# First convolution taps and carried-token copies on ScalarE, low parts behind the first block on VectorE, in an eight-core hybrid encoder block

## The chip, the cores and the metric

The kernel runs on all 8 cores of one Trainium2 chip as one program. Each core holds 256 of the 2048 tokens as its own output rows. The metric is the device time of the slowest core, in microseconds, as the median of several runs. A profile is of one execution; its rows are given for one core at a time.

TensorE (PE in the rows; its weight load is PEld), VectorE (DVE), ScalarE (ACT), GpSimd (POOL) and SyncE (SP, which only issues DMAs here) each run one list of instructions in order, and wait for each other by semaphores.

## The reference

One encoder block: a modulated RMS norm, one input projection that feeds four retention heads and four gated-delta heads (with a causal convolution of width 4 on their q, k and v), an output projection, a second modulated norm, a squared-ReLU MLP, and a final norm. All is float32.

```python
D_MODEL, SEQ, CHUNK, CONV_WIDTH, D_FF = 1024, 2048, 64, 4, 4096   # 4 + 4 heads of 128

def causal_depthwise_conv(x, w):
    return lax.conv_general_dilated(
        x, w[:, None, :], window_strides=(1,), padding=[(CONV_WIDTH - 1, 0)],
        dimension_numbers=("NWC", "WIO", "NWC"), feature_group_count=ch)

def token_mix(proj, positions, conv_w, a_log, dt_bias, ret_norm_w, gdn_norm_w):
    ...
    ro = from_chunks(retention_chunkwise(to_chunks(rq), to_chunks(rk), to_chunks(rv)))
    ...
    qkv = jax.nn.silu(causal_depthwise_conv(jnp.concatenate([gq, gk, gv], axis=-1), conv_w))
    gq, gk, gv = jnp.split(qkv, [GDN_QK_W, 2 * GDN_QK_W], axis=-1)
    ...
    go = from_chunks(gated_delta_rule_chunked(to_chunks(gq), to_chunks(gk), to_chunks(gv), g_c, beta_c))
    ...
    return jnp.concatenate([ret_out, gdn_out], axis=-1)

def reference(...):
    mod = jax.nn.silu(c) @ ada_w[l] + ada_b[l]
    shift_a, scale_a, gate_a, shift_m, scale_m, gate_m = jnp.split(mod, N_MOD, axis=-1)
    h = modulate(rmsnorm(x, norm_mix_w[l]), shift_a, scale_a)
    proj = h @ w_in[l]
    mixed = token_mix(proj, positions, ...)
    x = x + gate_a[:, None, :] * (mixed @ w_out[l])
    h = modulate(rmsnorm(x, norm_mlp_w[l]), shift_m, scale_m)
    x = x + gate_m[:, None, :] * (jnp.square(jax.nn.relu(h @ w_ff1[l])) @ w_ff2[l])
    return rmsnorm(x, norm_final_w)
```

## The kernel before

**Numbers in two parts.** Every large product is made of three fp32r matmuls per step: high weight by high activation (L559), high by low (L560), low by high (L561). The high part of a value is a ScalarE copy to fp32r, the low part a subtraction of the high part from the value. For the weights, a tile is 1024 x 512 in two halves of four steps; each half tile has its high parts made on ScalarE (`hi`, L897) and its low parts on VectorE (`lo`, L1657) or GpSimd (`lo`, L1864), three half tiles ahead of their use (`LEAD`). `LO_DVE` says which engine makes a low part: before the change VectorE has every odd half tile from number 128 on and GpSimd all others that are not fetched. Numbers 0 to 31 belong to the first block of tokens; in blocks 2 to 4 (32 to 127) both parts are fetched from memory, where the first block has saved them.

**Stages.** The key side of all tokens runs on every core in 4 blocks of 512 tokens. A unit is one head pair of one block; 16 units make 16 windows, and three more windows (own tokens' projections, retention output, delta output) follow: `WALK` = 19 windows of 24 slots each. In window w TensorE runs the four projection tiles of unit w (delta key GK, delta value GV, retention key RK, retention value RV) spread over the slots; `unit_*` solves the triangular system of unit w-1 (a fold of rows by L1411 and L1413, transposes L1422, products L573 and L578), `whole_*` closes unit w-2 and `chain_*` takes unit w-3 through its eight dependent state steps: k by state on TensorE (L712), r on VectorE (L1469), a product L715, z on ScalarE (L1087), the update's product L718 and the state update on VectorE (L1477). The fourth window of each block ends with the next block's modulated input, whose high parts ScalarE makes (L983) and whose low parts (`h_low`) VectorE makes for odd columns (L1275) and GpSimd for even ones (L1873). Behind the walk come the output projection, the second norm (`h2_low`: L1848 on VectorE, L1969 on GpSimd) and the MLP, 64 tiles of 256 columns.

**Convolution.** ScalarE evacuates the tiles GK and GV from PSUM into `pg` (L915, 512 new tokens behind 3 carried ones) in slots 5 and 11. VectorE then copies the 3 carried tokens of the block before from `hist` to the front of `pg` (L1361), the last three new ones back into `hist` (L1363), multiplies tap 0 (L1343) and adds taps 1 to 3 (L1346): slots 10, 11, 13, 14 for the key and 16, 18, 19, 20 for the value. A tanh on ScalarE and one VectorE instruction (L1353) close the silu.

**What sets the order.** Nothing is planned by a scheduler. Each engine's list is written as loops over windows and slots, and an engine that waits at its next instruction holds back everything behind it.

## Time and profile before

| | us |
|---|---|
| median of 3 runs | 1020.04 (1019.37 to 1021.48) |
| the profiled execution | 1028.47 |
| its span on the slowest core | 1026.7 |
| spans of the 8 cores | 1012.4 to 1026.7 |
| mean granted TensorE clock of the cores | 0.952 to 0.979 |
| busy on the slowest core: TensorE, VectorE, ScalarE, GpSimd | 951.9, 679.8, 524.6, 250.7 |

About 1.8 us of the profiled execution lie around its span. Cores 0 and 1 have the longest spans at the lowest clock. The rows below are of core 3, which has the shortest span and the highest clock; the walk of windows is the same on every core. An engine's idle time before an instruction stands in brackets behind the row, with what ended it.

### The profile page before, as it was taken

The page shows a single profiled execution, that of the slowest core. Times are in us where ns is not written, and L with a number is a line of the kernel's source. Part 1 is how long each engine was busy: PE and PEld are TensorE (multiplying, and loading weights), DVE is VectorE, ACT ScalarE, POOL GpSimd, SP SyncE. Part 2 cuts the span into 40 slices and gives each one's busy share as a digit, 9 for nine tenths or more (in the row PEclk, how much of TensorE's full clock was granted, in tenths as well). Part 3 has the DMA queues.
Part 4 walks back from the last instruction along what each step waited for, and adds up shares of the span by engine and source line. Part 5 has one row for each costly group of instructions (what it writes and reads, how often), then busy time and mean ns, then how long its engine had stood idle before and what let it go on. Part 6 is the DMA issues. An engine that isn't in the chain of part 4 may idle for free.

```text
span 1026.7 us, 17312 instructions; the slowest of 8 cores (1012.4 to 1026.7 us)
## 1 busy us (share of the span) xinstructions
PE 951.9 (93%) x6036; PEld 846.6 (82%) x6036; DVE 679.8 (66%) x1649; ACT 524.6 (51%) x1315; POOL 250.7 (24%) x202
## 2 busy tenths in 40 slices
PE   3897998999999999999999999988998899999997
PEld 3676877878888878788778888877998799999996
DVE  4856495876876786867677655767747455656664
ACT  3536647745456555545754544574334454555542
POOL 0334332200000120010030110132235343444441
PEclk9899899999999999999999999999877778999998
DMA  9996465767465557554556433122123345566562
GB/s 273 286 322 217 144 201 191 206 190 194 132 171 145 137 157 210 144 165 141 147 144 182 126 125 103 55 70 87 59 83 103 104 129 167 175 187 185 167 186 81
DMA packets 61255, 161.40 MB, mean 157 GB/s; under 512 B 5488, under 2 KB 6768, under 8 KB 60016
## 3 DMA queue, kind: packets, MB, share of 16 engines
q1 hardware_dynamic: 55840, 142.98, 46.1%
q10 hardware_dynamic: 5328, 17.30, 6.5%
q8 instruction: 49, 0.80, 0.3%
q14 instruction: 38, 0.31, 0.1%
HBM read 142.44 MB, written 17.83 MB: 156 GB/s over the span
## 4 chain that ended last, share of the span: by engine, by line
PE 67%; DVE 16%; ACT 7%; issue 6%; POOL 2%; DMA 1%; SPq 0%; DVEq 0%; ACTq 0%; POOLq 0%
PE acc L559 15%; PE acc L561 15%; PE acc L560 15%; PE pm L573 5%; PE pm L567 5%; PE pm L578 2%; POOL hT L1873 2%; DMA mixA<-in_ada_first 1%; ACT mixA L1008 1%; PE pm L715 1%; PE pm L712 1%; PE pm L718 1%; ACT mixB L1043 1%; DVE fold L1413 1%; PE pm L723 1%
## 5 line engine op out<-in xcount | busy, mean ns | idle before, releaser
L559 PE MATMUL acc<-hT,w 128*128 128x512 f32 (+2 forms) x960 | 363.4, 379 | 10.8 <-DVE hT L1275 3.1
L561 PE MATMUL acc<-hT,w 128*128 128x512 f32 (+2 forms) x960 | 337.5, 352 | 0.0
L560 PE MATMUL acc<-hT,w 128*128 128x512 f32 (+2 forms) x960 | 336.9, 351 | 0.0
L1864 POOL TENSOR_TENSOR w<-raw,w 128x512 fp32r<-128x512 f32 x120 | 160.9, 1346 | 257.6 <-ACT w L897 257.6
L559 PEld LDWEIGHTS acc<-hT,w 128*128 128x128 f32 x960 | 192.8, 201 | 29.1 <-issue 5.3
L561 PEld LDWEIGHTS acc<-hT,w 128*128 128x128 f32 x960 | 191.7, 200 | 23.0
L560 PEld LDWEIGHTS acc<-hT,w 128*128 128x128 f32 x960 | 193.2, 201 | 13.9 <-issue 0.7
L897 ACT ACTIVATE w<-raw 128x512 fp32r<-128x512 f32 x208 | 126.6, 625 | 37.0 <-DMA raw<-in_w_all 33.1
L1657 DVE TENSOR_TENSOR w<-raw,w 128x512 fp32r<-128x512 f32 x88 | 75.6, 859 | 22.2 <-ACT w L897 22.1
L573 PEld LDWEIGHTS pm<-compact,mixA 128*128 128x128 f32 x512 | 67.2, 195 | 13.2 <-DVE compact L1422 5.6
L1346 DVE SCALAR_TENSOR_TENSOR yc<-pg,para,yc 128x512 f32<-128x512 f32 x96 | 76.3, 795 | 0.4
L559 PE MATMUL acc<-hid,w 128*128 128x256 f32 x256 | 74.0, 289 | 0.0
L560 PE MATMUL acc<-hid,w 128*128 128x256 f32 x256 | 73.3, 286 | 0.0
L561 PE MATMUL acc<-hid,w 128*128 128x256 f32 x256 | 73.3, 286 | 0.0
L573 PE MATMUL pm<-compact,mixA 128*128 128x32 f32 x512 | 65.5, 272 | 4.5 <-DVE compact L1422 4.5
L1892 POOL TENSOR_TENSOR small<-small 128x4 f32<-128x4 f32 x16 | 16.1, 1007 | 218.8 <-DVE small L1375 218.8
L1477 DVE SCALAR_TENSOR_TENSOR states<-states,eg,pm 128x128 f32<-128x128 f32 x52 | 17.9, 344 | 69.6 <-PE pm L718 69.4
L1087 ACT ACTIVATE rz<-pm,small 128x128 f32<-128x128 f32 x56 | 21.0, 376 | 77.4 <-PE pm L715 77.0
L567 PE MATMUL pm<-mixA,X 128*128 128x128 f32 x384 | 52.7, 281 | 0.0
L567 PEld LDWEIGHTS pm<-mixA,X 128*128 128x128 f32 x384 | 49.6, 194 | 2.2
L559 PEld LDWEIGHTS acc<-hid,w 128*128 128x128 f32 x256 | 50.2, 196 | 0.3
L560 PEld LDWEIGHTS acc<-hid,w 128*128 128x128 f32 x256 | 50.3, 196 | 0.0
(261 smaller groups left out, 1614.5 us busy)
## 6 DMA issues: line engine op xcount, KB each, us to landing
raw<-in_w_all SPq DMA_DIRECT2D x104, 512.0 KB, 3.6
w<-w_split SPq DMA_DIRECT2D x96, 512.0 KB, 4.6
w_split<-w SPq DMA_DIRECT2D x32, 512.0 KB, 6.5
late<-in_ada_late ACTq DMA_DIRECT2D x30, 512.0 KB, 5.2
xb<-in_xT SPq DMA_DIRECT2D x8, 1024.0 KB, 8.8
mixA<-in_ada_first SPq DMA_DIRECT2D x12, 512.0 KB, 7.7
mixB<-in_ada_first SPq DMA_DIRECT2D x4, 512.0 KB, 11.7
late<-in_ada_late SPq DMA_DIRECT2D x2, 512.0 KB, 9.2
```

Source lines behind the costliest of these rows:

```text
L559: e.matmul(bank, whi, x[:, 0, :], start=first, stop=False)
L560: e.matmul(bank, whi, x[:, 1, :], start=False, stop=False)
L561: m = e.matmul(bank, wlo, x[:, 0, :], start=False, stop=last)
L567: m = e.matmul(sub(bank, t), sub(lhs, t), sub(rhs, t), start=True, stop=True)
L573: m = e.matmul(qsub(bank, t), sub(lhs, t), rhs[:, t, :], start=True, stop=True)
L578: m = e.transpose(sub(bank, t), sub(x, t), ident)
L897: e.activation(w2[:, 0, local % HALVES, :], raw[:, tile % NRAW, local % 2 * NT:(local % 2 + 1) * NT], ACT.Copy).then_inc(S["w_hi"], 1)
L1087: e.activation(z_of(n, t), fTR, ACT.Copy, scale=bnk(n)[:, t:t + 1]).then_inc(S["z_ready"], 1)
L1346: ins = e.scalar_tensor_tensor(out=y, in0=pg[:, i, j:j + NT], scalar=cw[:, j:j + 1], in1=y, op0=ALU.mult, op1=ALU.add)
L1657: e.tensor_tensor(w2[:, 1, local % HALVES, :], raw[:, tile % NRAW, local % 2 * NT:(local % 2 + 1) * NT], w2[:, 0, local % HALVES, :].bitca ...
L1864: e.tensor_tensor(w2[:, 1, local % HALVES, :], raw[:, tile % NRAW, local % 2 * NT:(local % 2 + 1) * NT], w2[:, 0, local % HALVES, :].bitca ...
L1873: e.tensor_tensor(hT[:, 1, j, :], xb[:, j, :], hT[:, 0, j, :].bitcast(F32), ALU.subtract).then_inc(S["h_lo_even"], 1)
```

## The change

1. All low parts of weights from half tile 128 on are made by VectorE (176 instead of 88); GpSimd keeps the 32 of the first block.
2. For the tiles GK and GV ScalarE copies the carried tokens in front, evacuates, multiplies tap 0 (a copy with a per-partition scale) and copies the new carried tokens out. VectorE keeps taps 1 to 3, one slot later than tap 0 was. A semaphore `first_tap` stands between them; the steps counted by `conv_steps` are three per half and not four.
3. `h_low` of blocks 2 to 4 runs on VectorE for all 8 columns; the first block's stays shared.
4. `h2_low` runs on VectorE for all 8 columns.
5. The gate weights' split on ScalarE moves from slot 6 to slot 3 of the first window. Two semaphores of the gates become one name.

TensorE's order is unchanged.

```diff
-LO_DVE = [local % 2 == 1 and local >= 8 * UNITS for local in range(2 * len(TILES))]
+LO_DVE = [local >= 8 * UNITS for local in range(2 * len(TILES))]
...
+            def tap(n, i):
+
+                if n == 0:
+                    e.wait_ge(S["silu_c"], 6)
+                e.wait_ge(S["y_v" if i else "y_k"], n)
+                e.wait_ge(S["proj_evac"], 4 * n + i + 1)
+                e.activation(yc[:, i, :], pg[:, i, 0:NT], ACT.Copy, scale=conv_w[:, n % HEADS, i, 0:1])
+                e.activation(hist[:, n % HEADS, i, :], pg[:, i, NT:NT + HIST], ACT.Copy).then_inc(S["first_tap"], 1)
...
                         if n:
-                            e.wait_ge(S["conv_steps"], 2 * TAPS * (n - 1) + TAPS * (i + 1))
+                            e.wait_ge(S["conv_steps"], 2 * HIST * (n - 1) + HIST * (i + 1))
+                        else:
+                            e.wait_ge(S["host_consts"], 3)
+                        e.activation(pg[:, i, 0:HIST], hist[:, n % HEADS, i, :], ACT.Copy)
                         dst = pg[:, i, HIST:HIST + NT]
...
                     e.activation(dst, bank, ACT.Copy).then_inc(S["proj_evac"], 1)
+                    if i in (GK, GV):
+                        tap(n, i)
                     return
...
-                    if w == 0 and s == 6:
+                    if w == 0 and s == 3:
                         e.wait_ge(S["wg_in"], 16)
...
                 e.tensor_tensor(hT[:, 1, j, :], xb[:, j, :], hT[:, 0, j, :].bitcast(F32), ALU.subtract).then_inc(
-                    S["h_lo_odd"], 1)
+                    H_LO[j % 2], 1)
...
                 for j in taps:
-                    if j == 0:
-                        ins = e.tensor_scalar(y, pg[:, i, 0:NT], cw[:, 0:1], None, ALU.mult)
+                    if j == 1:
+                        e.wait_ge(S["first_tap"], 2 * n + i + 1)
                     else:
-                        e.wait_ge(S["conv_steps"], 2 * TAPS * n + TAPS * i + j)
...
-                for i, at in ((0, (10, 11, 13, 14)), (1, (16, 18, 19, 20))):
-                    if s == at[0]:
-                        e.wait_ge(S["proj_evac"], 4 * n + i + 1)
-                        m = mark(e.tensor_scalar(pg[:, i, 0:HIST], hist[:, u, i, :], one, None, ALU.mult))
-                        after(m)
-                        m = mark(e.tensor_scalar(hist[:, u, i, :], pg[:, i, NT:NT + HIST], one, None, ALU.mult))
-                    conv(n, i, [j for j in range(TAPS) if at[j] == s])
+                for i, at in ((0, (11, 13, 14)), (1, (18, 19, 20))):
+                    conv(n, i, [j for j in range(1, TAPS) if at[j - 1] == s])
...
                 if u == 0 and 0 < b < NB:
-                    for j in range(KT // 2 + 1, KT, 2):
+                    for j in range(KT // 2, KT):
                         h_low(b, j)
...
                     if u == HEADS - 1 and b + 1 < NB and s == 23:
-                        for j in range(1, KT // 2, 2):
+                        for j in range(KT // 2):
                             h_low(b + 1, j)
...
-            for j in range(1, KT, 2):
+            for j in range(KT):
                 e.wait_ge(S["h2_hi"], j + 1)
                 e.tensor_tensor(hT[:, 1, j, NT - OWN:NT], hf[:, j, :], hT[:, 0, j, NT - OWN:NT].bitcast(F32),
-                                ALU.subtract).then_inc(S["h2_lo_odd"], 1)
+                                ALU.subtract).then_inc(H2_LO[j % 2], 1)
```

On GpSimd the two loops with `h_low` and the one with the second norm's low parts are taken out.

VectorE in the second window of the third block, around the state update of a chain step, before the change (`pg`, `hist` and `yc` are the convolution's, `fold` the triangular solve's):

```order
L1411 TENSOR_TENSOR fold<-pm,fold 128x4x6
L1413 TENSOR_TENSOR fold<-fold 128x4x6
L1361 TENSOR_SCALAR pg<-hist 128x3
L1363 TENSOR_SCALAR hist<-pg 128x3
L1343 TENSOR_SCALAR yc<-pg,para 128x512
L1411 TENSOR_TENSOR fold<-pm,fold 128x4x5
L1413 TENSOR_TENSOR fold<-fold 128x4x5
L1411 TENSOR_TENSOR fold<-pm,fold 128x4x4
L1413 TENSOR_TENSOR fold<-fold 128x4x4
L1346 SCALAR_TENSOR_TENSOR yc<-pg,para,yc 128x512
L1256 TENSOR_TENSOR dg<-dg,sqp 128x512
L1477 SCALAR_TENSOR_TENSOR states<-states,eg,pm 128x128
```

The same place after the change:

```order
L1418 TENSOR_TENSOR fold<-pm,fold 128x4x6
L1420 TENSOR_TENSOR fold<-fold 128x4x6
L1418 TENSOR_TENSOR fold<-pm,fold 128x4x5
L1420 TENSOR_TENSOR fold<-fold 128x4x5
L1418 TENSOR_TENSOR fold<-pm,fold 128x4x4
L1420 TENSOR_TENSOR fold<-fold 128x4x4
L1360 SCALAR_TENSOR_TENSOR yc<-pg,para,yc 128x512
L1270 TENSOR_TENSOR dg<-dg,sqp 128x512
L1484 SCALAR_TENSOR_TENSOR states<-states,eg,pm 128x128
```

The three instructions of the convolution's head have left the queue in front of the state update.

ScalarE in the same window before, from one z (L1087) to the solve's `X` (the DMA row is a transfer that this engine issues):

```order
L1087 ACTIVATE rz<-pm,small 128x128
L966 ACTIVATE sqp<-xb 128x512
L1167 DMA late<-in_ada_late 128x1024
L915 ACTIVATE pg<-acc 128x512
L1079 ACTIVATE X<-pm 128x512
L966 ACTIVATE sqp<-xb 128x512
```

And after:

```order
L1101 ACTIVATE rz<-pm,small 128x128
L980 ACTIVATE sqp<-xb 128x512
L1181 DMA late<-in_ada_late 128x1024
L920 ACTIVATE pg<-hist 128x3
L927 ACTIVATE pg<-acc 128x512
L906 ACTIVATE yc<-pg,para 128x512
L907 ACTIVATE hist<-pg 128x3
L1093 ACTIVATE X<-pm 128x512
L980 ACTIVATE sqp<-xb 128x512
```

One copy stands ahead of the evacuation, the tap and the other copy between it and `X`.

VectorE in the second of the three windows behind the units, around the rotation of the own keys (`rsw`), before:

```order
L1405 TENSOR_TENSOR mixA<-pm,mixB 128x512
L1469 SCALAR_TENSOR_TENSOR rz<-pm,negc,vnat 128x128
L1437 SCALAR_TENSOR_TENSOR mixB<-pm,ropes 128x4x64
L1439 TENSOR_TENSOR mixB<-pm,ropes 128x4x64
L1440 TENSOR_TENSOR mixB<-pm,ropes 128x512
L1443 TENSOR_TENSOR mixB<-mixB 128x512
L1657 TENSOR_TENSOR w<-raw,w 128x512
L1500 TENSOR_TENSOR rsw<-rsw,ropeT 128x1024
L1411 TENSOR_TENSOR fold<-pm,fold 128x4x7
L1413 TENSOR_TENSOR fold<-fold 128x4x7
```

And after:

```order
L1412 TENSOR_TENSOR mixA<-pm,mixB 128x512
L1664 TENSOR_TENSOR w<-raw,w 128x512
L1476 SCALAR_TENSOR_TENSOR rz<-pm,negc,vnat 128x128
L1444 SCALAR_TENSOR_TENSOR mixB<-pm,ropes 128x4x64
L1446 TENSOR_TENSOR mixB<-pm,ropes 128x4x64
L1447 TENSOR_TENSOR mixB<-pm,ropes 128x512
L1450 TENSOR_TENSOR mixB<-mixB 128x512
L1664 TENSOR_TENSOR w<-raw,w 128x512
L1507 TENSOR_TENSOR rsw<-rsw,ropeT 128x1024
L1418 TENSOR_TENSOR fold<-pm,fold 128x4x7
L1420 TENSOR_TENSOR fold<-fold 128x4x7
```

A low part of a weight now stands between the solve's product and the chain's r.

## Rows read from the trace of the kernel before

**Rows 1.** The page's first line: span of the slowest core.
```profile
span 1026.7 us, 17312 instructions; the slowest of 8 cores (1012.4 to 1026.7 us)
```
**Rows 2.** Span and mean granted TensorE clock, one core.
```profile
core 3: 1012.4 us, clock 0.979
```
**Rows 3.** Windows of core 3: length, busy PE, PEld, DVE, ACT, POOL, clock, DMA.
```profile
359.30:401.30 42.00, 41.21 (x240) 33.80 (x241) 33.86 (x99) 19.93 (x59) 7.24 (x5) 1.00 0.55 186
401.30:442.41 41.11, 38.92 (x238) 33.31 (x236) 29.47 (x80) 21.95 (x61) 4.64 (x3) 1.00 0.47 149
599.72:635.86 36.14, 36.14 (x219) 31.45 (x218) 21.56 (x65) 17.77 (x52) 3.32 (x4) 1.00 0.37 117
...
675.00:715.50 40.50, 32.45 (x265) 30.81 (x263) 29.81 (x68) 26.42 (x67) 12.07 (x11) 1.00 0.25 81
...
809.00:1010.00 201.00, 192.26 (x1570) 191.34 (x1570) 107.98 (x217) 102.18 (x209) 85.30 (x67) 0.97 0.52 161
```
**Rows 4.** TensorE's waits on core 3, 30 to 680 us: total, times, longest.
```profile
PE pm L718 <- ACT rz L1087: 5.0, 6, 1.7
PE pm L712 <- DVE states L1477: 4.9, 6, 1.5
PE pm L573 <- DVE compact L1422: 3.8, 2, 2.1
PE pm L715 <- DVE rz L1469: 3.4, 6, 0.7
```
**Rows 5.** Timeline, core 3, 421 to 424.6 us: start, duration, instruction, idle before.
```profile
421.06 0.16 DVE L1361 TENSOR_SCALAR pg<-hist 128x3 f32<-128x3 f32 x1
...
421.33 0.48 DVE L1343 TENSOR_SCALAR yc<-pg,para 128x512 f32<-128x512 f32 x1
...
423.71 0.34 DVE L1477 SCALAR_TENSOR_TENSOR states<-states,eg,pm 128x128 f32<-128x128 f32 x1
...
424.11 0.49 PE L712 MATMUL pm<-states,yk 128*128 128x128 f32 x2 [1.50 <-DVE states L1477]
```
**Rows 6.** Timeline, core 3: low parts of a block's input, blocks 1 and 3.
```profile
35.94 0.69 DVE L1275 TENSOR_TENSOR hT<-xb,hT 128x512 fp32r<-128x512 f32 x1 [0.72 <-ACT hT L983]
...
357.86 4.69 POOL L1873 TENSOR_TENSOR hT<-xb,hT 128x512 fp32r<-128x512 f32 x3 [21.57 <-ACT hT L983]
358.34 3.06 DVE L1275 TENSOR_TENSOR hT<-xb,hT 128x512 fp32r<-128x512 f32 x2 [0.54 <-ACT hT L983]
```
**Rows 7.** ScalarE groups (busy us, mean ns) and one timeline row, core 3.
```profile
L1043 ACT ACTIVATE mixB<-mixB,small 128x128 f32<-128x128 f32 x64 | 21.0, 437 | 0.0
...
L983 ACT ACTIVATE hT<-xb 128x512 fp32r<-128x512 f32 x32 | 18.2, 626 | 0.3
...
406.69 0.21 ACT L1023 ACTIVATE eg<-pm 128x48 f32<-128x48 f32 x1
```
**Rows 8.** Timeline, core 3: ScalarE's z in the window from 480 us.
```profile
496.05 0.37 ACT L1087 ACTIVATE rz<-pm,small 128x128 f32<-128x128 f32 x1 [0.51 <-PE pm L715]
```
**Rows 9.** Timeline, core 3, in the tail: VectorE beside GpSimd.
```profile
688.41 0.68 DVE L1657 TENSOR_TENSOR w<-raw,w 128x512 fp32r<-128x512 f32 x1
689.01 2.29 DVE L1500 TENSOR_TENSOR rsw<-rsw,ropeT 128x1024 f32<-128x1024 f32 x1
...
708.56 1.22 DVE L1500 TENSOR_TENSOR rsw<-rsw,ropeT 128x1024 f32<-128x1024 f32 x1
...
688.72 1.50 POOL L1864 TENSOR_TENSOR w<-raw,w 128x512 fp32r<-128x512 f32 x1 [0.79 <-ACT w L897]
```
**Rows 10.** Low parts of weights on both engines, core 3, 675 to 790 us.
```profile
L1657 DVE TENSOR_TENSOR w<-raw,w 128x512 fp32r<-128x512 f32 x19 | 14.2, 749 | 11.9 <-ACT w L897 11.8
...
L1864 POOL TENSOR_TENSOR w<-raw,w 128x512 fp32r<-128x512 f32 x20 | 28.8, 1445 | 48.5 <-ACT w L897 48.5
```
**Rows 11.** Timeline, core 3: VectorE in an output tile and an FF tile.
```profile
798.01 0.69 DVE L1657 TENSOR_TENSOR w<-raw,w 128x512 fp32r<-128x512 f32 x1 [1.01 <-ACT w L897]
...
906.20 0.42 DVE L1685 SCALAR_TENSOR_TENSOR yc<-acc,yc 128x256 f32<-128x256 f32 x1 [1.44 <-ACT yc L950]
```

More of the change, by code:

```diff
@@ L987, in front @@
                 if s == 16:
-                    e.wait_ge(S["conv_steps"], 2 * TAPS * n + TAPS)
+                    e.wait_ge(S["conv_steps"], 2 * HIST * n + HIST)
                     e.wait_ge(S["y_k"], n)
@@ L1000, in front @@
                 if s == 21:
-                    e.wait_ge(S["conv_steps"], 2 * TAPS * (n + 1))
+                    e.wait_ge(S["conv_steps"], 2 * HIST * (n + 1))
                     e.wait_ge(S["gt_out"], n)
@@ L1198, in _ @@
                             e.wait_ge(S["own_evac"], 3 * HEADS)
-                            e.activation(gate_tanh[:, :, :], rgates, ACT.Tanh, scale=0.5).then_inc(S["tanh_rg"], 1)
+                            e.activation(gate_tanh[:, :, :], rgates, ACT.Tanh, scale=0.5).then_inc(S["tanh_gates"], 1)
                         if s == 5:
@@ L1207, in _ @@
                             e.wait_ge(S["own_evac"], 4 * HEADS)
-                            e.activation(gate_tanh[:, :, :], zgates, ACT.Tanh, scale=0.5).then_inc(S["tanh_gz"], 1)
+                            e.activation(gate_tanh[:, :, :], zgates, ACT.Tanh, scale=0.5).then_inc(S["tanh_gates"], 1)
                         if s == 22:
@@ L1341, in conv @@
                 for j in taps:
-                    if j == 0:
-                        ins = e.tensor_scalar(y, pg[:, i, 0:NT], cw[:, 0:1], None, ALU.mult)
-                    else:
-                        e.wait_ge(S["conv_steps"], 2 * TAPS * n + TAPS * i + j)
-                        ins = e.scalar_tensor_tensor(out=y, in0=pg[:, i, j:j + NT], scalar=cw[:, j:j + 1], in1=y, op0=ALU.mult,
-                                                     op1=ALU.add)
+                    if j == 1:
+                        e.wait_ge(S["first_tap"], 2 * n + i + 1)
+                    else:
+                        e.wait_ge(S["conv_steps"], 2 * HIST * n + HIST * i + j - 1)
+                    ins = e.scalar_tensor_tensor(out=y, in0=pg[:, i, j:j + NT], scalar=cw[:, j:j + 1], in1=y, op0=ALU.mult,
+                                                 op1=ALU.add)
                     ins.then_inc(S["conv_steps"], 1)
@@ L1811, in _ @@
                         if s == 2:
[L1812 removed]
+                            twice_silu(S["tanh_gates"], 1, rgates, gate_tanh[:, :, :], rgates, S["y_gates"])
                         if s == 4:
@@ L1927, in _ @@
                 b, u = divmod(w, HEADS)
-                if u == 0 and 0 < b < NB:
-                    for j in range(KT // 2, KT, 2):
-                        h_low(b, j)
                 for s in range(SLOTS):
@@ L1939, in _ @@
                         rms_power(b + 1)
-                    if u == HEADS - 1 and b + 1 < NB and s == 23:
-                        for j in range(0, KT // 2, 2):
-                            h_low(b + 1, j)
                     if w == UNITS + 1:
@@ L1966, in _ @@
             own_power(0)
-            for j in range(0, KT, 2):
-                e.wait_ge(S["h2_hi"], j + 1)
-                e.tensor_tensor(hT[:, 1, j, NT - OWN:NT], hf[:, j, :], hT[:, 0, j, NT - OWN:NT].bitcast(F32),
-                                ALU.subtract).then_inc(S["h2_lo_even"], 1)
             for d in range(FIRST_FF * KT, len(TILES) * KT):
```

10 lines of the change are left out of this document (4 added, 6 removed).

## The prediction, made before the changed kernel ran

> **What bounds the kernel now.** I read the spans and clocks of the cores first, then a table of program windows on one core, then what TensorE waits for, and last the timelines around those waits. The profiled execution took 1028.47 us with a span of 1026.7 us on its slowest core [rows 1], 8.4 us above the median of 1020.04 us. Core 3, which has the highest granted clock, 0.979, and a span of 1012.4 us, gives the timelines [rows 2], because on it a missing microsecond is a wait and not a slower clock. I work out a difference in us, check it against that execution, and subtract it from the median, since the walk is the same in both.
>
> In the table of windows TensorE is busy 36.14 of 36.14 us in the window from 599.72: there it is the bound and nothing that another engine does can pay. In the windows of the loop before that it is not: 42.00 us where a block begins, and 41.11 us in the next one with only 38.92 busy. In the tail, from 675.00, 32.45 of 40.50 are busy, and in the FF stage 192.26 of 201.00 [rows 3]. So the gain has to come out of the waits inside about twelve loop windows and the tail. The list of waits names them between 30 and 680 us: state products L712 wait 4.9 us for VectorE's state update L1477, L718 5.0 us for ScalarE's L1087, L573 3.8 us for the transposes L1422, L715 3.4 us for L1469 [rows 4]. Three of the four releasers are VectorE instructions that stand in its one static order behind work that this change takes away, and the fourth is ScalarE, which gets that work.
>
> **Convolution head, 32 halves (k and v of 16 units).** VectorE loses L1361, L1363 and L1343. In the window at 401.30 they begin at 421.06, and the 0.48 us of L1343 begin at 421.33, so they hold VectorE until at most 421.81: 0.75 us by the ends, and 0.7 us is what I take, since starts overlap a little [rows 5]. The state update L1477 starts at 423.71 in that same queue with nothing that keeps VectorE idle between, and L712 starts on TensorE after a wait of 1.50 us [rows 5]. The wait is longer than the cut, so the cut passes on whole. It holds for three windows of this kind (the second of blocks 1 to 3): 3 x 0.7 = 2.1 us less. In the two windows of the fourth kind, L712 waits about 0.35 us each, all of which goes: 0.7 us less. In block 0 the two L573 waits (3.8 us together, longest 2.1) and one L712 wait of 0.6 us have a convolution head in front of their releaser: 0.7 + 0.7 + 0.6 = 2.0 us less. In the very first window no chain of units exists yet, and the gate chain waits for ScalarE, which now does the value half's evacuation and tap before the gates' exponentials: 1.0 us later, less 0.7 us of the cut that the gate chain gains, 0.3 us more.
>
> ScalarE gains three instructions per half. It has no 128x512 copy with a per-partition scale in this trace. The nearest rows are a 128x512 copy without one, 626 ns, and a scaled 128x128 one, 437 ns [rows 7]: the lower end is 0.63 us, the upper end 0.63 + 0.44 = 1.06, as if a whole small one lay on top. I take 0.70 because the size agrees with the first row and only the scale with the second. A small ScalarE copy takes 0.21 us [rows 7], two of them overlap with their neighbours to about 0.3. So each half costs ScalarE 1.0 us, 32 us over the kernel, in windows where it is busy 21.95 of 41.11 [rows 3]. What it delays is whatever stands behind the evacuation: the chain's z copy L1087 and the solve's copies. The tightest place that I found is in the window at 480 us, where L1087 had idled only 0.51 us for TensorE [rows 8]; z comes up to 0.5 us late there, which L718 reaches only behind tile matmuls, so I charge nothing. If that cover is missing, it costs 0.5 us in each of about 12 windows, 6 us.
>
> Here a rule speaks against the change. The trace shows this multiplication at 0.48 us on VectorE [rows 5] and nothing shorter than 0.63 us for the size on ScalarE. The Trainium skill, "ScalarE: Activation LUTs", section Rules for kernel authors, says to use VectorE and not ScalarE for a multiplication, and the section What ACT_TABLE_LOAD costs gives 186 ns + 0.833 ns per element and 93 ns for a pointer operand, which for 512 elements is an estimate of 0.71 us. By that price the sum is unchanged to 0.01 us per half; by the rule itself the change should lose, which is the first rival.
>
> **Block starts, 3 of them.** The eight low parts of the next block's input are shared by VectorE and GpSimd today. Alone, one takes VectorE 0.69 us; at 358 us two take it 3.06 us while three take GpSimd 4.69 us [rows 6]. All on VectorE, four then take about 4 x 0.65 = 2.6 us, where it needed 3.06 and more for its two and TensorE waited for GpSimd's; VectorE is no later and usually about 0.5 us earlier, and GpSimd's end, the last of the four, moves from about 362.6 to 361. Behind it stands L1469, whose product L715 waits at most 0.7 us [rows 4]. Then ScalarE's run of exponentials is next late, so I take 0.7 us each, 2.1 us less; the ends are 0 (ScalarE already bounds it) and 1.5 us each.
>
> **Low parts of the weights and the tail.** From 675 to 790 GpSimd makes 20 low parts and VectorE 19, of 749 ns there [rows 10]; from the start of one to the start of what follows it is 0.60 us where nothing overlaps, 688.41 to 689.01 [rows 9], and that is what one costs. VectorE is idle for about a third of the tail, and of some 26 new ones from 660 us on I place 13 where the chain of the last units runs through VectorE: 13 x 0.6 = 7.8 us more. The ends are 5 and 20 of them, 3 and 12 us. Against this, twelve VectorE instructions between 675 and 790 are stretched, each while a GpSimd one runs: L1500 takes 2.29 us at 689.01 and 1.22 us at 708.56, with GpSimd's subtraction of 1.50 us at 688.72 across the first [rows 9]. The twelve differences add up to 9.4 us, the first of them 1.07. Nearly all of them are in front of a wait of TensorE, so 9.4 us less, and 0.7 us of other small shifts at their ends bring back a little: together -0.9 us. In the output tiles VectorE, which holds the high order of evacuation and low part there, now takes two low parts per tile in line behind ScalarE's copies; the extra one is 0.69 us and waited 1.01 us for its copy [rows 11], and about half of it is seen by TensorE in three or four tiles, 1.2 us more, with 0 and 3 as ends. The second norm's eight low parts come out even, 0.2 us less: TensorE's first product comes later and the following ones sooner. In the FF stage TensorE is 96% busy [rows 3] and VectorE waits 1.44 us in each tile for ScalarE [rows 11], which hides one more low part of 0.6 us: 0. Without that cover each of 64 tiles would lose up to 0.2 us, 13 us. Tail: -0.9 + 1.2 - 0.2 + 0 = +0.1; I charge 0.
>
> **Sum.** -2.1 - 0.7 - 2.0 + 0.3 - 2.1 + 0 = -6.6 us. From the profiled 1028.5 that is 1021.9, and from the median 1020.04 it is 1013.4 us.
>
> **Rivals.**
> *ScalarE becomes the bound.* Each half puts 1.0 us in front of z, the solve's copies and the high parts of the weights. For it: L1087's slack of 0.51 us [rows 8], and L718 already waits 5.0 us for ScalarE [rows 4]. Against it: ScalarE is idle almost half of each window [rows 3]. It decides from about 0.7 us seen on half of the 32 halves on: 16 x 1.0 = 16 us more, with 6.6 less, +9.4: 1029 us, slower than before. The Trainium skill's rule above is this case.
> *VectorE becomes the bound behind the loop.* If the stretched instructions aren't stretched by GpSimd, the relief of 9.4 us is gone while the 13 low parts stay: +7.8 + 1.2, with -6.6: 1022.4; with 20 on the path and in-order waits for ScalarE 1027. Against it: the stretch comes only with GpSimd running [rows 6, 9]. The Trainium skill, "SBUF - State Buffer", section Who interferes with whom, says that a VectorE instruction with two SBUF inputs contends with a GpSimd one that reads SBUF, and that one blocks the other for its whole length; rows 6 and 9 agree (0.69 against 1.53 us each).
> *The gain is hidden.* VectorE is earlier, but TensorE or ScalarE's run is what ends each window: then only the two L573 waits and part of the L712 ones pay, 2 us, and the output tiles take it back: 1019.5, within 0.2%.
> *More than I count.* All of L712's and L573's waits go (4.9 + 3.8 us), block starts give 1.5 us each, and only 5 low parts lie on the path in the tail, 5 us: -18: 1002 us.
>
> **How the numbers follow.** Forecast 0.52, more 0.12, hidden 0.14, VectorE behind the loop 0.10, ScalarE 0.12. A measurement of this kernel can tell about 0.2%, 2.0 us, from no change: faster is under 1018.0, slower over 1022.1. Faster is 0.52 + 0.12 + 0.02 of the hidden case = 0.66, slower 0.12 + 0.08 = 0.20, same 0.14. The forecast's own range takes the tail's ends (-5 and +4) and ScalarE's upper price: 1007 to 1019. With both rivals only 0.2 together beyond it above, the range for 8 in 10 goes from 1003 to 1024.
>
> **What would show it.** After the change the waits of L712 on L1477 should be down from 4.9 to about 2 us and the two L573 waits from 3.8 to about 2.4; the block-start low parts should take 0.69 us each; the windows at 42.0 and 41.1 us should be about 41.3 and 40.4; L1500 should take 1.22 us both times; ScalarE's new copy 0.70 us. It is wrong if L718 waits grow by more than 3 us, if the tail from 636 us to the start of FF is over 3 us longer, or if FF windows show TensorE waiting for low parts of VectorE.

## The result and the profile after

Changed kernel over kernel before: **0.988** (0.985 to 0.992), 1.2% faster. Its median is 1011.85 us, the lowest run 1009.48, against 1019.37 as the lowest of before; 1013.4 was forecast. In some executions of every kernel two cores run at a granted clock near 0.95 and end some 10 us later, as cores 0 and 1 did in the profiled execution of before [rows 1]; whole times carry this as noise, so stretches are compared below. The median of the eight cores' spans, called median core span below, was 1006.2 to 1007.6 us in 12 of its 14 executions, against 1014.4 to 1018.9 us in 29 of 31 of the kernel before, about 9.6 us less; 6.6 us less was forecast.

The page of the changed kernel, its first two parts, answering to [rows 1]:

```profile
span 1007.8 us, 17346 instructions; the slowest of 8 cores (1005.0 to 1007.8 us)
...
PE 933.1 (93%) x6036; PEld 830.1 (82%) x6036; DVE 689.3 (68%) x1657; ACT 552.2 (55%) x1411; POOL 112.6 (11%) x98
```

Core 3 went from 1012.4 us [rows 2] to 1005.0. VectorE is busy 9.5 us longer than before (679.8), with 88 more low parts and without the convolution's heads, ScalarE 27.6 us longer (524.6), GpSimd 138 us less (250.7).

Windows of core 3 after, to set beside [rows 3] (length, then busy us of TensorE, its weight load, VectorE, ScalarE, GpSimd, then clock); the last two are the second output tiles up to the first MLP product, and the MLP:

```profile
351.22:392.94 41.72, 41.17 (x244) 33.90 (x242) 31.29 (x96) 22.12 (x65) 2.30 (x2) 1.00 0.69 192
392.94:433.54 40.60, 38.92 (x237) 33.30 (x236) 28.28 (x74) 23.88 (x67) 4.63 (x3) 1.00 0.52 146
588.69:624.81 36.12, 36.12 (x219) 31.45 (x218) 20.54 (x59) 19.52 (x58) 3.32 (x4) 1.00 0.38 117
778.05:805.13 27.08, 17.74 (x133) 16.42 (x132) 15.01 (x35) 11.96 (x27) 1.42 (x2) 0.85 0.29 97
805.13:1005.00 199.87, 192.05 (x1570) 190.88 (x1570) 139.74 (x271) 99.38 (x200) 0.70 (x1) 0.97 0.52 164
```

A block's start lost 0.3 us, its second window 0.5, and the TensorE-bound window stayed. The output tiles stand out: before, they took 2.3 us less. (There a wait followed TensorE's first MLP step, at 810.96; the row ends behind it, where the MLP runs on.)

```profile
789.06:813.84 24.78, 17.79 (x133) 16.44 (x133) 13.13 (x31) 12.73 (x29) 8.77 (x10) 0.85 0.32 107
```

TensorE's waits between 30 and 669 us, against [rows 4]:

```profile
PE pm L718 <- ACT rz L1101: 5.0, 6, 1.8
...
PE pm L715 <- DVE rz L1476: 2.2, 3, 0.8
PE pm L712 <- DVE states L1484: 2.1, 3, 1.0
PE pm L573 <- DVE compact L1429: 2.0, 2, 1.6
```

The three waits for VectorE fell by 5.8 us together; the one for ScalarE kept its 5.0 us, though ScalarE has 27.6 us more to do.

Below, each stretch is the time from its first tile product to that of the next, median of the eight cores of one profiled execution, worked out from the traces in us. "Lows" are the low parts of weights.

| stretch | before | after | taps alone | lows alone | all but lows |
|---|---|---|---|---|---|
| block 1: first window | 37.8 | 38.0 | 38.1 | 38.1 | 37.9 |
| second | 43.6 | 40.6 | 42.4 | 44.1 | 41.6 |
| third | 38.72 | 36.26 | 36.28 | 38.73 | 36.28 |
| fourth | 41.84 | 40.91 | 41.31 | 41.85 | 40.91 |
| blocks 2 to 4: first, each | 42.02 | 41.67 | 42.03 | 42.03 | 41.67 |
| second, of blocks 2 and 3, each | 41.11 | 40.58 | 40.58 | 41.11 | 40.58 |
| third, of blocks 2 and 3, each | 37.74 | 37.42 | 37.44 | 37.74 | 37.42 |
| fourth, of blocks 2 and 3, each | 39.40 | 38.47 | 38.87 | 39.43 | 38.48 |
| tail up to the second output tiles | 119.9 | 118.0 | 120.0 | 116.7 | 121.3 |
| second output tiles | 21.9 | 26.9 | 21.4 | 24.5 | 23.5 |
| MLP and end | 202.0 | 199.9 | 202.6 | 201.4 | 199.3 |

The MLP's rows move with the clock by up to 1.5 us and the start of the MLP lies on either side of a border, so the last two are to be read as a sum. The first block's second window moves too: with the same loop its median lies between 40.6 and 42.4 us in nine executions (the changed kernel's is the shortest), and between 43.6 and 44.1 in three with the loop of before; the means over their cores are 42.0 and 43.9. It goes with its clock: the changed kernel's cores took 40.5 to 40.6 us at a mean clock of 0.96 and 44.0 at 0.84.

### The profile page after: what moved, and what is told of

Same layout as the page of the kernel before. It is cut to its first block, busy times and chain, and to the rows that moved or that the text cites. A ratio compares the mean times of both kernels' runs of the same rounds, so it can differ in the third digit from the quotient of the medians.

```text
span 1007.8 us, 17346 instructions; the slowest of 8 cores (1005.0 to 1007.8 us)
## 1 busy us (share of the span) xinstructions
PE 933.1 (93%) x6036; PEld 830.1 (82%) x6036; DVE 689.3 (68%) x1657; ACT 552.2 (55%) x1411; POOL 112.6 (11%) x98
## 4 chain that ended last, share of the span: by engine, by line
PE 50%; issue 25%; DVE 13%; ACT 9%; DMA 1%; POOL 0%; ACTq 0%; DVEq 0%; SPq 0%; POOLq 0%
PE acc L559 9%; PE acc L561 9%; PE acc L560 9%; PE pm L567 6%; PE pm L573 5%; ACT mixA L1022 2%; PE pm L578 2%; PE pm L715 1%; PE pm L712 1%; PE pm L718 1%; ACT mixB L1057 1%; DMA xb<-in_xT 1%; ACT hT L997 1%; PE pm L723 1%; ACT w L897 1%
## 5 line engine op out<-in xcount | busy, mean ns | idle before, releaser
L559 PE MATMUL acc<-hT,w 128*128 128x512 f32 (+2 forms) x960 | 357.3, 372 | 12.3 <-DVE hT L1855 4.7
L561 PE MATMUL acc<-hT,w 128*128 128x512 f32 (+2 forms) x960 | 331.3, 345 | 0.0
L560 PE MATMUL acc<-hT,w 128*128 128x512 f32 (+2 forms) x960 | 331.0, 345 | 0.0
L559 PEld LDWEIGHTS acc<-hT,w 128*128 128x128 f32 x960 | 185.8, 194 | 29.8 <-issue 6.4
L561 PEld LDWEIGHTS acc<-hT,w 128*128 128x128 f32 x960 | 184.5, 192 | 22.9
L560 PEld LDWEIGHTS acc<-hT,w 128*128 128x128 f32 x960 | 186.0, 194 | 13.8 <-issue 0.7
L1664 DVE TENSOR_TENSOR w<-raw,w 128x512 fp32r<-128x512 f32 x176 | 121.0, 692 | 26.0 <-ACT w L897 25.6
L573 PEld LDWEIGHTS pm<-compact,mixA 128*128 128x128 f32 x512 | 65.5, 191 | 10.7 <-DVE compact L1432 3.9
L1360 DVE SCALAR_TENSOR_TENSOR yc<-pg,para,yc 128x512 f32<-128x512 f32 x96 | 73.6, 767 | 0.4
L559 PE MATMUL acc<-hid,w 128*128 128x256 f32 x256 | 72.9, 285 | 0.1
L560 PE MATMUL acc<-hid,w 128*128 128x256 f32 x256 | 72.4, 283 | 0.0
L561 PE MATMUL acc<-hid,w 128*128 128x256 f32 x256 | 72.4, 283 | 0.0
L573 PE MATMUL pm<-compact,mixA 128*128 128x32 f32 x512 | 64.1, 269 | 2.3 <-DVE compact L1429 2.3
L1871 POOL TENSOR_TENSOR w<-raw,w 128x512 fp32r<-128x512 f32 x32 | 43.5, 1366 | 78.4 <-ACT w L897 78.4
L1012 ACT ACTIVATE gsums<-consts,gparts 128x128 fp32r<-128x128 f32 x128 | 39.1, 391 | 19.3 <-DVE gparts L1348 19.3
L559 PEld LDWEIGHTS acc<-hid,w 128*128 128x128 f32 x256 | 49.1, 192 | 0.4 <-issue 0.2
```

The lines of the kernel that those rows point to most:

```text
L559: e.matmul(bank, whi, x[:, 0, :], start=first, stop=False)
L560: e.matmul(bank, whi, x[:, 1, :], start=False, stop=False)
L561: m = e.matmul(bank, wlo, x[:, 0, :], start=False, stop=last)
L573: m = e.matmul(qsub(bank, t), sub(lhs, t), rhs[:, t, :], start=True, stop=True)
L1012: ins = e.activation(sub(part, t), upper, ACT.Copy, scale=g)
L1360: ins = e.scalar_tensor_tensor(out=y, in0=pg[:, i, j:j + NT], scalar=cw[:, j:j + 1], in1=y, op0=ALU.mult, op1=ALU.add)
```

## The experiments

**One part alone.** Taps and carried-token copies on ScalarE, everything else as before: before, with the change's second and fifth part.

> Before, with the convolution's first taps and carried-token copies on ScalarE alone; all low parts stay where they were before. Theory A (the taps make the loop's gain): on core 3 the windows that are the second of a block (41.11 us before) come to about 40.6, the last of a block (39.4) to about 38.5, the second and third window of the first block fall together by 2 to 5 us, block starts stay at 42.0, the tail and the output tiles stay as before; the whole is 6 to 9 us faster than before. Theory B (ScalarE's added 1.1 us per half is the price, and the gain of the change came from the low parts): within 2 us of before or slower, with longer waits of L718 for ScalarE.

Ratio to before 0.994 (0.989 to 0.999); the median core span is 1008.6 to 1010.5 us in seven of ten executions, some 7 us less than before. The loop's windows came as in theory A, to 0.1 us, but for the last of a block, which fell by 0.53 us and not by 0.9; the second to fourth windows of the first block together lost 4.2 us. What the changed kernel has beyond it, 0.36 at each block's start and 0.40 in the window ahead of it, is the input's low parts: the kernel with all but the low parts of weights has both, too. Low parts of weights alone:

```diff
-LO_DVE = [local % 2 == 1 and local >= 8 * UNITS for local in range(2 * len(TILES))]
+LO_DVE = [local >= 8 * UNITS for local in range(2 * len(TILES))]
```

> Before, with only the low parts of weights behind the first block moved to VectorE. Theory A: the loop stays as before up to 636 us; the stretch from the first own projection tile to the second part of the output tiles is within 1.5 us of before (added work against freed contention); the output tiles up to the first MLP product are 1.5 to 2.5 us longer, since each half tile then takes 2.10 us in VectorE's and ScalarE's loop against 1.88 on TensorE; the whole is 1 to 4 us slower. Theory B: the end of contention with GpSimd pays for more than it costs, 2 to 5 us faster.

Ratio 1.001 (0.998 to 1.005). The loop stayed, the output tiles and MLP grew by 2.1 us, and the tail shrank by 3.2 us, more than theory A's 1.5. So the part is worth nothing by itself: what the tail wins, the output tiles take.

**The lows left out.** The changed kernel with that line as before:

> The changed kernel with the low parts of weights shared with GpSimd as before (odd ones on VectorE). Theory A: the loop is as in the changed kernel, the output tiles lose their 2.10 us loop, and the tail is within 1.5 us: 1 to 4 us faster than the changed kernel, 10 to 13 us faster than before. Theory B: GpSimd's low parts stretch VectorE in the tail again, 2 to 5 us slower than the changed kernel.

Ratio 0.992 (0.988 to 0.995), so no faster than the changed kernel as a whole; the output tiles and MLP came 4.0 us sooner, the tail 3.2 us later. Theory A was half wrong: the low parts do pay in the tail.

**Where the output tiles' time went.** The even low parts that are made during the second output tiles back on GpSimd, and the second norm's even ones too:

```diff
-LO_DVE = [local >= 8 * UNITS for local in range(2 * len(TILES))]
+LO_DVE = [local >= 8 * UNITS and not (local % 2 == 0 and 171 <= local <= 178) for local in range(2 * len(TILES))]
```

> The changed kernel with two places undone: the even low parts that are made during the second half of the output tiles are GpSimd's again, and so are the even low parts of the second norm. Theory A: from the first of these tiles to the first unbroken MLP product 24.8 us as before instead of 27.1, nothing else moves: about 2 us (1.5 to 3) faster than the changed kernel. Theory B (the late start of the MLP comes from the second norm's order on VectorE, or from its clock, and not from the output tiles' loop): under 0.7 us gained.

Ratio 0.989 (0.984 to 0.993). Output tiles and MLP 22.2 + 201.7 = 223.9 us against 226.8, theory A. With the same line and the second norm left on VectorE:

> The changed kernel with the even low parts of weights that are made during the second half of the output tiles given back to GpSimd; the second norm's low parts stay on VectorE. Theory A (VectorE's low parts make these tiles' loop 2.10 us per half tile): the output tiles up to the first MLP product fall from 26.9 us to 23.5 and the MLP stays at 199.6: 3 us faster than the changed kernel. Theory B (the second norm on VectorE alone is what makes the MLP start late): 26 us or more, under 1 us gained.

Ratio **0.984** (0.979 to 0.990), lowest run 1006.28, 3.2 us under the changed kernel's. The two ratios' intervals overlap, but the median core span doesn't: 1002.9 to 1004.5 us in four of six executions, against 1006.2 to 1007.6. **This version beats both kernels.** Output tiles 24.3, MLP 199.8: 2.7 us won by the place of four instructions, nothing elsewhere. Theory A foresaw 23.5 for the output tiles. The second norm's place made no difference, 224.1 us here and 223.9 with it shared. The changed kernel there, VectorE and ScalarE:

```profile
785.26 0.48 DVE L1684 SCALAR_TENSOR_TENSOR xb<-acc,small,xb 128x256 f32<-128x256 f32 x1
785.77 0.42 ACT L960 ACTIVATE mixB<-xb 128x256 f32<-128x256 f32 x1 [1.15 <-DVE xb L1684]
786.10 0.62 ACT L897 ACTIVATE w<-raw 128x512 fp32r<-128x512 f32 x1
786.75 0.69 DVE L1664 TENSOR_TENSOR w<-raw,w 128x512 fp32r<-128x512 f32 x1 [1.01 <-ACT w L897]
787.36 0.48 DVE L1684 SCALAR_TENSOR_TENSOR xb<-acc,small,xb 128x256 f32<-128x256 f32 x1
```

It is a ring: evacuation, square on ScalarE, high part behind it on ScalarE, low part on VectorE, next evacuation behind it, 2.10 us around (785.26 to 787.36) with each engine waiting for the other. The version with the split:

```profile
784.93 0.48 DVE L1684 SCALAR_TENSOR_TENSOR xb<-acc,small,xb 128x256 f32<-128x256 f32 x1
...
786.16 0.48 DVE L1684 SCALAR_TENSOR_TENSOR xb<-acc,small,xb 128x256 f32<-128x256 f32 x1 [0.74 <-issue]
786.46 1.30 POOL L1871 TENSOR_TENSOR w<-raw,w 128x512 fp32r<-128x512 f32 x1 [2.23 <-ACT w L897]
...
788.25 0.48 DVE L1684 SCALAR_TENSOR_TENSOR xb<-acc,small,xb 128x256 f32<-128x256 f32 x1
```

Every other evacuation no longer has a low part in front, and two take 3.32 us (784.93 to 788.25) instead of 4.20. From there on they follow TensorE, which is busy 7.52 of 7.52 us over four half tiles, 1.88 us each. The even low parts of the MLP on GpSimd as well:

> As the one before, and the even low parts made during the MLP on GpSimd too, so that VectorE makes all of them only up to the output tiles. If VectorE's and GpSimd's contention in the MLP doesn't reach TensorE, which is busy 96% there: output tiles 23.5 us, MLP 198.5 us as in the kernel that shares them everywhere, 4 us faster than the changed kernel. If it does: MLP 200 us or more.

Ratio 0.994 (0.990 to 0.999), but the median core span is 1003.8 to 1005.0 us in nine of ten executions, close to the version before; output tiles 24.3 and MLP 199.5 us, within 0.3 us of it. The MLP doesn't care who makes them; the 198.5 us expected didn't come. And the even ones made in the second tail window too:

```diff
+LO_DVE = [local >= 8 * UNITS and not (local % 2 == 0 and (171 <= local <= 178 or 143 <= local <= 154)) for local in range(2 * len(TILES))]
```

> As the version that gives the even low parts of the second output tiles back to GpSimd, and those made in the second of the three windows behind the units as well, where the changed kernel takes 41.47 us against 40.47 before. If each window is limited by its own VectorE list: that window 40.5, the neighbours as they were, 1 us faster than the version without it. If the low parts there only shift the wait into the next window, or contention returns: within 0.5 us or slower.

The ratio is 0.987 (0.975 to 0.998), and the window's median over the cores is 42.1 us, which says nothing, as the clock differs between cores. At equal clock the window is 1 us shorter: 40.5 us against 41.5 on cores at 1.00, 42.1 against 43.1 at 0.96, with the neighbouring windows as they were. So it is limited by its own VectorE list; on the whole time this isn't shown.

**Is ScalarE close to a bound?** A second tap into a tile that nobody reads:

```diff
+                if n:
+                    e.wait_ge(S["first_tap"], 2 * n + i - 1)
+                e.activation(spare[:, i, :], pg[:, i, 0:NT], ACT.Copy, scale=conv_w[:, n % HEADS, i, 0:1])
                 e.activation(yc[:, i, :], pg[:, i, 0:NT], ACT.Copy, scale=conv_w[:, n % HEADS, i, 0:1])
```

> The changed kernel with a second ScalarE copy of the same form (128x512, per-partition scale, into a tile that nobody reads) ahead of each first tap: 32 more of 0.73 us, 23 us of ScalarE time. Theory A (ScalarE has room beside the chain): the loop's windows lengthen by less than 0.25 us each, under 4 us in all. Rival (ScalarE is the bound that the change has come close to): 0.6 us or more in most of the windows, 8 us or more in all.

Of the group of ScalarE's copies (32 of them, busy us, mean ns) and the window that was 40.60:

```profile
L909 ACT ACTIVATE spare<-pg,para 128x512 f32<-128x512 f32 x32 | 23.2, 726 | 3.0 <-ACT pg L931 0.4
...
393.72:434.29 40.57, 38.89 (x237) 33.30 (x236) 28.29 (x74) 25.08 (x69) 4.64 (x3) 1.00 0.48 155
```

With 23.2 us more on ScalarE every loop window from the third on stays within 0.35 us of the changed kernel's, nearly all within 0.05. Only the first block's second window grew, to 43.5 us from the 40.6 to 42.4 of the kernels with single taps, behind a wait that I turn to below. But for that one window, the rival is refuted by as much work again.

**Is contention in the tail real?** GpSimd subtracts two constant tiles into a tile that nobody reads, when it made an even low part before:

```diff
+                if k % 4 == 0 and 8 * UNITS <= ahead <= 170 and ahead % 2 == 0:
+                    e.wait_ge(S["w_hi"], split_index(ahead) + 1)
+                    e.wait_ge(S["w_lo"], 2 * SAVED + (ahead - 8 * UNITS) // 2)
+                    e.tensor_tensor(spare[:, 0, :], flat(consts[:, 0:4, :]), flat(consts[:, 0:4, :]), ALU.subtract).then_inc(
+                        S["w_lo"], 1)
```

> The changed kernel with GpSimd doing a subtraction of two constant 128x512 tiles into a tile that nobody reads, at the time at which it made each even low part before (22 of them up to the output tiles). VectorE keeps all low parts, so only the contention comes back. Theory A (that contention had cost VectorE 9 us in the tail, which the change won and paid out again for the low parts): VectorE instructions there take 1.2 to 2.3 us again and the stretch from the first own tile to the output tiles is 5 to 9 us longer than in the changed kernel. Theory B (the contention was beside the critical path): under 2 us longer.

The tail of core 3 before, after, and with these subtractions, one row of the windows of each kernel:

```profile
671.88:789.06 117.18, 100.49 (x811) 96.62 (x810) 81.88 (x160) 57.84 (x129) 42.54 (x35) 0.99 0.26 86
```
```profile
660.82:778.05 117.23, 101.28 (x811) 97.23 (x810) 85.75 (x179) 57.93 (x129) 15.16 (x15) 0.99 0.28 86
```
```profile
661.74:788.69 126.95, 104.67 (x812) 100.09 (x810) 93.61 (x179) 58.04 (x129) 39.96 (x35) 0.96 0.24 80
```

The same 179 VectorE instructions are busy 7.9 us longer, and the stretch is 9.7 us longer on this core and 11.5 by the medians, above theory A's 5 to 9. (The clock is 0.96 instead of 0.99, and TensorE's busy time 3.4 us longer; how much of the stretch that costs is not shown.) From 81.88 to 85.75 VectorE took on 19 low parts at only 3.9 us, because the contention that went with them gave most of it back.

**The first block's third window.** It lost 2.5 us where 0.7 had been forecast. On core 3 the granted clock behind the wait at L573 differs. Before (wait 1.70 us, until 142.54), then after (0.45 us, until 138.88):

```profile
130.00:142.00 12.00, 10.44 (x56) 8.10 (x54) 11.45 (x31) 3.66 (x8) 5.65 (x5) 1.00 0.80 235
142.00:145.00 3.00, 2.46 (x13) 2.19 (x14) 2.97 (x7) 1.28 (x5) 0.00 (x0) 0.84 0.43 165
145.00:149.00 4.00, 4.00 (x23) 3.54 (x22) 3.61 (x8) 2.23 (x6) 0.62 (x1) 0.69 0.00 0
```
```profile
138.40:141.40 3.00, 2.55 (x16) 2.27 (x16) 2.97 (x7) 1.35 (x5) 0.00 (x0) 1.00 0.85 320
141.40:145.40 4.00, 4.00 (x29) 3.40 (x27) 4.00 (x8) 3.62 (x11) 1.51 (x1) 1.00 0.35 137
```

Before, TensorE waited, the clock fell to its lower level, 1.2 GHz, for a part of the next 7 us, and 23 products fitted in 4 us; after, the clock stayed at 2.4 GHz and 29 did. It looks as if the wait cost twice, but it did not. On core 5 of the kernel before, the clock stayed at 1.00 behind the same wait (1.69 us), and the window took 38.77 us, as on core 3 (38.73), for TensorE waited another 1.34 us at a later product of the same solve:

```profile
142.00:145.00 3.00, 2.67 (x16) 2.36 (x17) 3.00 (x6) 1.49 (x5) 0.00 (x0) 1.00 0.52 201
145.00:149.00 4.00, 3.75 (x25) 3.06 (x23) 3.97 (x8) 3.60 (x12) 1.29 (x1) 1.00 0.00 0
...
150.09 0.52 PE L573 MATMUL pm<-compact,mixA 128*128 128x32 f32 x3 [1.34 <-DVE compact L1425]
```

The window's length goes with VectorE's list. Core 3 before, then after:

```profile
142.18 0.31 DVE L1422 STREAM_TRANSPOSE compact<-compact 128x128 f32<-128x128 f32 x1
...
146.10 0.16 DVE L1361 TENSOR_SCALAR pg<-hist 128x3 f32<-128x3 f32 x1
...
146.76 0.68 DVE L1271 TENSOR_TENSOR xb<-xb,pm 128x512 f32<-128x512 f32 x1
...
155.56 0.31 DVE L1429 STREAM_TRANSPOSE compact<-compact 128x128 f32<-128x128 f32 x1
```
```profile
138.51 0.31 DVE L1429 STREAM_TRANSPOSE compact<-compact 128x128 f32<-128x128 f32 x1
...
150.46 0.31 DVE L1436 STREAM_TRANSPOSE compact<-compact 128x128 f32<-128x128 f32 x1
```

From the solve's first transpose to the next VectorE took 13.38 us, 13.42 on core 5, and 11.95 after; of the 1.4 us the value half's head is 0.66 (146.10 to 146.76). The first transpose comes 0.96 us earlier in the window, which makes 2.4 us together. To see whether the head's time on VectorE set the first wait, one VectorE copy went back to the place of the key half's head (slot 10) in this window and in the second of the third block:

```diff
+                if n in (2, 9) and s == 10:
+                    e.tensor_scalar(spare[:, n // 9, :], flat(consts[:, 0:5, :]), 1.0, None, ALU.mult)
```

> The changed kernel with one more VectorE instruction (128x640 copy by a factor of one, about 0.6 us, into a tile that nobody reads) in two windows only, the third of the first block and the second of the third, at the place where the convolution's head stood before. Theory A (the wait of TensorE at L573 in the third window costs twice: its own length, and then matmuls at the lower granted clock behind it): that window, 36.28 us, comes to 37.5 to 38.5, 1.2 us or more for 0.6 of VectorE, with a stretch at a granted clock of 0.5 to 0.7 behind the wait as before the change; the other window, 40.58 us, comes to 41.0 to 41.1 at a clock of 1.00. Theory B (each us of VectorE passes on once): about 0.5 us in both.

The other window followed theory A: 41.0 us for 0.40 us of VectorE from start to start, wait at L712 1.23 us instead of 0.96:

```profile
415.55 0.49 DVE L1372 TENSOR_SCALAR spare<-consts 128x640 f32<-128x640 f32 x1
415.95 0.17 DVE L1421 TENSOR_TENSOR fold<-pm,fold 128x20 f32<-128x20 f32 x1
```
```profile
395.79:436.81 41.02, 39.08 (x237) 33.30 (x236) 28.68 (x75) 23.78 (x67) 4.64 (x3) 1.00 0.46 144
```

The third window of the first block did not move at all: 36.28 us. Two such copies there, 0.8 us:

> The changed kernel with two such VectorE copies (128x640, 0.40 us from start to start) in the third window of the first block alone, 0.8 us where the convolution's head took 0.7. With one of them the wait at L573 there stayed at 0.6 us, since VectorE's fold steps were held by GpSimd's low parts less by as much. Theory A (the head's length set that wait, once it is as long as it was): the wait comes to 1.2 us or more, the clock behind it falls to 0.5 to 0.7 for some microseconds, and the window comes from 36.3 to 37.5 us or more. Theory B (the wait follows from where the fold steps fall between GpSimd's subtractions): wait and window stay within 0.4 us of the changed kernel.

36.28 us again, theory B. Neither run puts back the value half's head, which stands behind that wait, so the head as a whole is not ruled out. And the other half of the edit, the kernel before with ScalarE's three copies in this window only, into a tile that nobody reads:

```diff
+                        if n == 2:
+                            e.activation(spare[:, i, 0:HIST], consts[:, 0, 0:HIST], ACT.Copy)
...
+                    if n == 2 and i in (GK, GV):
+                        e.activation(spare[:, i, HIST:HIST + NT], flat(consts[:, 0:4, :]), ACT.Copy, scale=conv_w[:, 0, i, 0:1])
+                        e.activation(spare[:, i, HIST + NT:], consts[:, 0, 0:HIST], ACT.Copy)
```

> The kernel before, with three ScalarE copies of the changed kernel's sizes (128x3, 128x512 with a per-partition scale, 128x3; into a tile that nobody reads) around the evacuations of GK and GV in the third window of the first block alone; VectorE keeps the convolution's head. Theory A (what shortened the wait at L573 in that window is that ScalarE makes the weights' high parts later, so that GpSimd's subtractions fall elsewhere among VectorE's folds): the window falls from 38.7 to 37.5 us or less though every engine has more to do. Theory B (it needs the head gone from VectorE): 38.5 us or more.

38.75 us, theory B: ScalarE's copies don't make the difference by themselves, nor does the key half's head. The rows show what stands between, ahead of the wait: GpSimd's low parts of the first block, which both kernels have, stretch VectorE instructions by where they fall. In the last kernel, then in the one with two copies on VectorE:

```profile
137.79 1.82 DVE L1352 SCALAR_TENSOR_TENSOR yc<-pg,para,yc 128x512 f32<-128x512 f32 x1
...
140.32 1.04 DVE L1419 TENSOR_TENSOR fold<-fold 128x12 f32<-128x12 f32 x1
```
```profile
133.96 0.75 DVE L1361 SCALAR_TENSOR_TENSOR yc<-pg,para,yc 128x512 f32<-128x512 f32 x1
...
135.42 0.47 DVE L1424 TENSOR_TENSOR fold<-fold 128x12 f32<-128x12 f32 x1
```

The same two instructions are 1.64 us apart in length. Which shift moves GpSimd's subtractions out of the way was not settled.

## Why the prediction was right, and where it was not

The time, 1013.4 us forecast against 1011.85, and the sign came out; several of the terms did not, and the saving was half as much again as forecast.

- **Waits in the second windows of blocks 2 to 4.** 0.7 us each was forecast, 0.53 to 0.56 came. The mechanism is shown: a copy of 0.40 us at that place brings 0.42 us back. The term was too large, because 421.06 to 421.73 was not all the head's: before, the head began 0.10 us behind a fold's start, where in the changed kernel the next fold needs 0.21 us after it, so the head had covered 0.11 us of the folds' own wait.
- **Fourth windows.** 0.35 us forecast, 0.93 measured, of which the taps are 0.53 and the input's low parts 0.40. The third windows' 0.32 us each was forecast as nothing.
- **Block starts.** 2.1 us forecast; 3 x 0.36 in the starts and 3 x 0.40 in the windows ahead of them make 2.3. VectorE made four in 2.50 us, as forecast, where three on GpSimd had taken 4.69 [rows 6]. The forecast had the whole gain in the starts; half of it came in the windows ahead.
- **First block.** -2.0 + 0.3 us forecast, about -6.2 by the table, -5.5 by the means over all executions with either loop. The step that failed is that each L573 wait loses the head's 0.7 us and that nothing else in the window changes. In the third window the wait lost 1.25 us, and VectorE's list behind it is 1.4 us shorter, 0.66 of that by the value half's head. The rest goes by how GpSimd's subtractions fall, which is argued from rows and not shown by a run. In the second window the table's 3.0 us are 1.9 by the means; the rest is the clock of one execution. Core 3 had been chosen because a missing microsecond on it is a wait and not a slower clock; in the first block its clock fell, too.
- **Tail.** The relief was forecast as 9.4 us and the load as 7.8. The experiment that brings the contention back costs 9.7 to 11.5 us, and with 129.5 us against the 121.3 of the kernel that shares the low parts it puts the load at about 8.3. The net is -1.8 us by the table and -3.2 by the kernel with lows alone, where -0.9 was forecast: right in kind, the relief somewhat too low. It isn't the same on every core: core 3 took 117.2 us before and after, and the medians fell in the last of the three windows, from 32.3 to 30.4 us, where core 3 had 30.5 already.
- **Output tiles and MLP.** The term that went most against the change: +1.0 us (1.2 - 0.2 + 0) forecast, +3.0 measured (226.8 against 223.8), the upper end that was given. The place and the mechanism were named, but the ring was priced as half a low part in three or four tiles, where it is 2.10 us against 1.88 in nearly every half tile and a wait of TensorE at the end, before the norm's sums, of 1.5 us, 0.3 before.
- **ScalarE's price.** 0.70 us was taken for the tap and 0.3 for both small copies; the groups of the changed kernel:

```profile
L906 ACT ACTIVATE yc<-pg,para 128x512 f32<-128x512 f32 x32 | 23.3, 727 | 3.3 <-ACT pg L927 0.4
L907 ACT ACTIVATE hist<-pg 128x3 f32<-128x3 f32 x32 | 6.1, 190 | 0.0
L920 ACT ACTIVATE pg<-hist 128x3 f32<-128x3 f32 x32 | 7.1, 222 | 44.1 <-PE acc L561 30.7 <-DVE small L1493 13.4
```

  The two small copies are 0.41 us, and a half is 1.14 us where 1.0 was taken. The tap is 727 ns where VectorE's was 479, so the multiplication is dearer on ScalarE, and it pays all the same, since VectorE's time is on the way to TensorE there and ScalarE's is not. By the Trainium skill, "ScalarE: Activation LUTs", section What ACT_TABLE_LOAD costs, 512 elements with one pointer operand are an estimate of 0.71 us, 3% under the row. The Trainium skill's rule for the multiplication (the same page, section Rules for kernel authors), as a rival with 12 in 100, is refuted for this place.
- **Rivals.** VectorE as the bound behind the loop shows in the output tiles alone. "Hidden" fell with the taps' windows. "More than I count" named the waits of L712 and L573, of which 2.1 and 2.0 us are left; more did come in the first block, by what is told above.
- **Signs.** The waits came as named (2.1 and 2.0 us; L1500's successor took 1.22 us both times), L718's didn't grow, and no MLP row shows TensorE waiting for low parts of weights. One sign of being wrong, a tail over 3 us longer up to the MLP, is just met: 144.9 us by the table against 141.8. With the MLP behind it, which then starts unbroken, it is 1.0 us.

Together, from the forecast's -6.6 us: first block 4.5 us more won than forecast, blocks 2 to 4 0.3 more (-5.2 against -4.9), tail 0.9 more, output tiles and MLP 2.0 more lost. That is -10.3; the windows' medians sum to -10.6 (1016.2 to 1005.6). The forecast time lay as close as it did because two misses of opposite sign stood in it, and because it was subtracted from 1020.04 us, the median of three executions, where 31 later ones of the same kernel have 1021.96. That closeness is luck: about 10 us were saved, and 6.6 were forecast.

## What to carry to other kernels

Move work to the engine whose time nobody waits for, even where it is dearer there: 27.6 us more on ScalarE left TensorE's wait for it in the loop at 5.0 us, and in blocks 2 to 4 a wait of TensorE fell by as much as VectorE's queue was cut. An engine freed of contention can take over the work that made it, but look at each stretch by itself: in a ring of two engines (evacuate, square, high, low) one instruction more is seen in every turn, and there four of them were better left on the third engine. Where a wait is followed by a lower granted clock, look at a core on which it isn't: here the fall cost 1.7 us in one window and nothing in another, where TensorE would have waited for VectorE anyway.

## What was not expected of the hardware

Behind waits of equal length the granted clock fell on some cores and not on others. In the first block's third window, before, TensorE waited 1.67 to 1.70 us at L573 on all eight cores; the window's clock is 0.96 on six of them and 1.00 on two, and it took 38.7 to 38.8 us on all. In the second window of the changed kernel core 3 waited 1.60 us and kept 1.00, while core 5, after 1.57 us, shows 0.81 over the 9 us behind the same place; there the windows took 40.6 and 42.3 us. With a doubled tap a longer wait earlier in that window, 4.50 us instead of 3.75, is followed by a granted clock of 0.52 on core 3 for 8.7 us, but on core 1 of the changed kernel it is 0.50 for as long behind 3.74 us:

```profile
79.30:88.00 8.70, 8.67 (x30) 7.58 (x31) 2.92 (x7) 5.46 (x17) 2.86 (x3) 0.52 0.56 200
```

GpSimd's subtractions stretch VectorE's instructions by where they begin, a fold of 0.17 us to 0.47 or to 1.04 in the rows above. The Trainium skill, "SBUF — State Buffer", section Who interferes with whom, tells of an exclusive lock for the whole of an instruction. The fold that took 1.04 us agrees with it: it ended at 141.36, and GpSimd's subtraction, 1.27 us from 140.06, at 141.33.
